# Order of ScalarE's exponential and its copy of transposed probabilities in an attention step

**Trace summary.** How to read it: one execution, slowest core, us unless ns; L and a number is a source line. 1 busy time by engine, 2 the same in 40 slices (tenths; PEclk the granted TensorE clock), 3 DMA queues, 4 the chain that set the end, 5 groups by cost and what they waited for, 6 DMA issues and landing times.

```text
span 2546.0 us, 45948 instructions
## 1 busy us (share of the span) xinstructions
PE 2300.0 (90%) x15044; PEld 1862.7 (73%) x15044; DVE 1403.1 (55%) x1981; ACT 948.5 (37%) x1596; POOL 1134.8 (45%) x751
## 2 busy tenths in 40 slices
PE   5999999997458999989999996899999999899899
PEld 3999999997248998979989994445445455354499
DVE  4789988898791013166555663344443444444523
ACT  4555656665351012233102331434433344244311
POOL 0798889988563214434545544222222222220221
PEclk7999999998769999989999998999999999999999
DMA  2222222222033121025332427999999999999312
GB/s 110 71 74 68 72 80 64 72 75 70 19 107 130 45 68 42 27 92 159 121 126 103 175 94 273 383 405 383 380 397 371 341 381 381 367 372 391 147 51 81
DMA packets 142255, 456.25 MB, mean 179 GB/s; under 512 B 27441, under 2 KB 36274, under 8 KB 141170
## 3 DMA queue, kind: packets, MB, share of 16 engines
q1 hardware_dynamic: 119762, 387.73, 41.7%
q0 software_dynamic: 19712, 55.03, 6.3%
q10 hardware_dynamic: 2592, 11.14, 1.1%
HBM read 399.78 MB, written 56.13 MB: 179 GB/s over the span
## 4 chain that ended last, share of the span: by engine, by line
PE 59%; POOL 12%; issue 9%; DVE 9%; DMA 6%; ACT 4%; SPq 1%; ACTq 0%; POOLq 0%; DVEq 0%
PE PS L507 10%; PE PS L509 10%; PE PS L508 10%; POOL ACC L1239 6%; PE PS L808 4%; PE PS L787 4%; PE PS L758 4%; DMA KV<-ck 3%; PE PS L741 3%; PE PS L825 3%; PE PS L515 2%; PE PS L720 2%; POOL WL L1212 2%; DMA KV<-cv 1%; POOL ACC L1235 1%
## 5 line engine op out<-in xcount | busy, mean ns | idle before, releaser
L1212 POOL TENSOR_TENSOR WL<-RAW,WH 128x1024 fp32r<-128x1024 f32 (+1 forms) x113 | 293.2, 2595 | 393.7 <-ACT WH L879 386.7
L1570 DVE SCALAR_TENSOR_TENSOR PS<-UX,CWT,PS 128x1024 f32<-128x1024 f32 (+1 forms) x672 | 466.3, 782 | 0.0
L540 PE MATMUL PS<-HH,WH 128*128 128x384 f32 (+1 forms) x1152 | 378.5, 329 | 20.7 <-DVE HL L1556 20.7
L542 PE MATMUL PS<-HH,WL 128*128 128x384 f32 (+1 forms) x1152 | 377.4, 328 | 0.0
L541 PE MATMUL PS<-HL,WH 128*128 128x384 f32 (+1 forms) x1152 | 377.2, 327 | 0.0
L1358 POOL DMA_DIRECT2D QI<-qX_scr x128 | 76.7, 606 | 509.3 <-PE PS L720 505.7
L1239 POOL TENSOR_TENSOR ACC<-ACC,PROD 128x1088 f32<-128x1088 f32 x112 | 284.6, 2541 | 31.3 <-ACT PROD L931 25.1
L507 PE MATMUL PS<-GH,WH 128*128 128x384 f32 (+1 forms) x768 | 256.4, 334 | 16.7 <-DVE KC L1641 10.1
L509 PE MATMUL PS<-GH,WL 128*128 128x384 f32 (+1 forms) x768 | 255.4, 333 | 0.0
L508 PE MATMUL PS<-GL,WH 128*128 128x384 f32 (+1 forms) x768 | 254.2, 331 | 0.0
L540 PEld LDWEIGHTS PS<-HH,WH 128*128 128x128 f32 x1152 | 217.3, 189 | 24.7 <-issue 13.7
(11 more groups left out here) (229 smaller groups left out, 4625.3 us busy)
## 6 DMA issues: line engine op xcount, KB each, us to landing
KV<-ck SPq DMA_DIRECT2D x256, 512.0 KB, 10.5
KV<-cv SPq DMA_DIRECT2D x256, 512.0 KB, 10.8
RAW<-wA SPq DMA_DIRECT2D x48, 512.0 KB, 3.5
RAW<-wB SPq DMA_DIRECT2D x33, 512.0 KB, 3.5
QI<-qX_scr POOLq DMA_DIRECT2D x192, 64.0 KB, 5.5
RAW<-wP SPq DMA_DIRECT2D x16, 640.0 KB, 3.9
zT_scr<-ZS ACTq DMA_DIRECT2D x16, 544.0 KB, 2.7
Z<-zT_scr SPq DMA_DIRECT2D x16, 544.0 KB, 3.6
```

The lines of the kernel that those rows point to most:

```text
L540: pe.matmul(out, WH[w][:, kk], HH[:, k, a:b], start=k == 0, stop=False)
L542: mm = pe.matmul(out, WL[w][:, kk], HH[:, k, a:b], start=False, stop=k == KD - 1)
L1212: pool.tensor_tensor(WL[s][:, 0:n], RAW[s][:, 0:n], WH[s][:, 0:n].bitcast(F32), ALU.subtract).then_inc(s_lo, 1)
L1570: i = dve.scalar_tensor_tensor(out=o, in0=x, scalar=w[:, j:j + 1], in1=o, op0=ALU.mult, op1=ALU.add)
```

**Starting point.**

| what | value |
|---|---|
| median of three runs | 2547.67 us (2546.33 to 2551.48) |
| profiled execution: time, span | 2547.7 us, 2546.0 us |
| busy over the span: PE, DVE, ACT, POOL | 2300.0, 1403.1, 948.5, 1134.8 us |
| 2000 to 2100 us: PE, DVE, ACT busy of 100 us | 96.41, 47.32, 39.47 us |
| 2000 to 2100 us: DMA share, rate | 1.01, 377 GB/s |

**Task.**

```python
def fox_attend(q, k, v, cq, ck, q_pos, k_pos):
    s = jnp.einsum('bqhd,bkhd->bhqk', q, k).astype(jnp.float32) * (HEAD_DIM ** -0.5)
    s = s + (jnp.transpose(cq, (0, 2, 1))[..., :, None] - jnp.transpose(ck, (0, 2, 1))[..., None, :])
    mask = k_pos[None, :] <= q_pos[:, None]
    s = jnp.where(mask, s, jnp.finfo(jnp.float32).min)
    p = jax.nn.softmax(s, axis=-1).astype(v.dtype)
    return jnp.einsum('bhqk,bkhd->bqhd', p, v)
...
    return (o * jax.nn.silu(z)) @ w_out
```

**Patch.** In each step of ScalarE's attention program the block that takes the exponential of step `t` is moved ahead of the block that copies the transposed probabilities of step `t - 1`. The waits, operands and sizes of both are the same.

```diff
                     if t == NG:
                         act.wait_ge(s_qn, b + 1)
                         act.activation(SC[:, PAST:PAST + RS], PS[:, 4, 0:RS], ACT.Copy).then_inc(s_sc, 1)
+                    if real:
+                        n = P * (item + 1)
+                        act.wait_ge(s_nm, 16 * b + t + 1)
+                        atleast(act, s_trp, evacs(b, t - 2) if started(b) or t > 1 else 0)
+                        act.activation(PP[hl][:, 0:n], PS[:, 2 * hl:2 * hl + 2, :].rearrange("p a n -> p (a n)")[:, 0:n],
+                                       ACT.Exp, bias=NMX[hl][:], accum_out=SMP[hl][:]).then_inc(s_p, 1)
                     if started(b) or t > 0:
...
                             act.activation(PT[tp % 2][:, a:e], PS[:, 5 + c, 0:e - a], ACT.Copy).then_inc(s_ev, 1)
                     if not real:
                         continue
-                    n = P * (item + 1)
-                    act.wait_ge(s_nm, 16 * b + t + 1)
-                    atleast(act, s_trp, evacs(b, t - 2) if started(b) or t > 1 else 0)
-                    act.activation(PP[hl][:, 0:n], PS[:, 2 * hl:2 * hl + 2, :].rearrange("p a n -> p (a n)")[:, 0:n],
-                                   ACT.Exp, bias=NMX[hl][:], accum_out=SMP[hl][:]).then_inc(s_p, 1)
```

**Predicted.** TensorE was taken to set the pace, with transfers close behind. Losses of about 3 us per head pair, some 21 us over seven, less a few us absorbed, left some 16 us: 2563 us, range 2547 to 2576.

**After the run.** New time over old: 1.0062, so slower.

The changed kernel takes 2564.57 us (median of 6 runs, 2562.92 to 2568.69), the kernel before 2548.87 us beside it (2545.09 to 2555.20): ratio 1.0062, 95% interval 1.0047 to 1.0078, 15.7 us slower. 2563 us had been predicted.

The account below looks back on a forecast made before the run.

Parts of the forecast that it names:

- 0.9 us in the step of 384 columns: TensorE already waits for the copy there; the output product was to move from 2026.27 to about 2027.2, 0.9 us lost.
- some 0.5 us in three others: Step of 896 columns: output product moves from 2016.00 to some 2016.5, 0.5 us lost; as much estimated in two similar steps.
- 0.1 to 0.35 us in four or five more: Estimated loss of 0.1 to 0.35 us in each of four or five other steps of a head pair.
- 3 us per head pair, 21 us in seven: Step losses together: about 3 us per head pair, some 21 us over the seven pairs with an output product.
- Small steps: Steps with small scores were to pass with nothing lost.
- An earlier exponential: Its gain, an earlier normalisation, was said to be wanted by TensorE only a step later.
- a return of a few us: Waits for keys and pauses at loop boundaries were to absorb delays: a few us back, some 16 us staying.
- The first half: Waits for keys absorb delays, giving back part of a few us.
- The second half: Pauses at loop boundaries absorb delays, giving back part of a few us.
- The other side: Transfers set the pace, delays vanish in their slack, earlier exponential smooths decode steps: about 2540 us; chance of faster 0.12.

**Why the prediction was right, and where a part of it was not.**

- **The cause.** The change made the kernel 15.7 us slower because the output product on TensorE, which writes over the PSUM bank of the transposed probabilities, waits for ScalarE to copy them out, and that copy now stands behind an exponential that waits for VectorE's maximum. TensorE's wait for this copy rose from 2.6 us in 7 places to 16.2 us in 29. With the maximum taken over 128 columns only, so that the exponential could start sooner, the changed order lost 6.1 us; the same shortening in the old order moved the time by 0.2 us.
- **Where it costs.** Forecast were 0.9 us in the step of 384 columns, some 0.5 us in three others, 0.1 to 0.35 us in four or five more. From output product to output product the steps grew by 0.75 us in that of 384 columns (step 8), by 0.63, 0.40 and 0.37 us (steps 2, 6 and 10), and by 0.08 to 0.20 us in five more. With the exponential first in those four steps alone the kernel lost 13.8 us, and each other step kept its old length. The 0.9 us was a little too much: in that step the copy starts 0.10 us before the exponential's sum has been read out (at 2028.92 us, the reading ends at 2028.83 + 0.19), and the half it needs takes some 0.5 us.
- **The sum.** Forecast were 3 us per head pair, 21 us in seven; measured 2.9 us per pair. The forecast's own terms add up to between 2.8 and 4.2 us, so the 3 us took their lower end. Small steps lost nothing, as forecast, and no step became shorter. An earlier exponential by itself brought TensorE nothing: with the short maximum in the old order, ScalarE's wait for the maximum fell from 13.9 to 2.1 us (1660 to 2380 us) and the kernel's time moved by 0.2 us.
- **What comes back.** Forecast was a return of a few us, from waits for keys and from the pauses at loop boundaries. The first half holds: time beyond the usual step lengths fell from 13.7 to 5.9 us. With half the cached bytes loaded, where no product waits for keys, the two orders stood 22.4 us apart instead of 15.7 us. The second half is wrong: the attention loop takes two head pairs per pass, and the two intervals between output products that lie over a loop boundary absorbed nothing and grew by 2.5 us in sum. So the forecast return of 5 us (21 less 16) and the net 5.3 us agree in part by luck: the waits gave back more than a few us, and the unforeseen loss took some of it away.
- **The other side.** It was held possible that the transfers set the pace, with their engines busy at nearly full share throughout. With half the bytes the DMA share fell to 0.64 and the step lengths stayed as they were; the old order gained 19.5 us, through the waits for keys that went and shorter pauses at the loop boundaries. With full load the queue that issues the transfers itself stood still for 140.2 us of 720 us until TensorE released a slot. So a full share here went with transfers that ran ahead of TensorE, and TensorE felt them only in a few waits and at the loop boundaries.
- The Trainium skill, page "Perfetto Trace Analysis", section "Optimizing Tensor Performance", advises that independent groups of matmuls rotate through PSUM banks, so that one group's evacuation overlaps the next one's work. Here transposes and output product share a bank, and the product waited up to 1.2 us for the copy. What a bank of its own for that product would save is not shown, as no such kernel was run.

**What to carry to other kernels.**

On an engine that works in program order, place first what is ready first, if the engine that sets the pace waits for it: here the copy cost nothing while it filled the wait for the maximum, and behind the exponential it ended later by the rest of that wait and the exponential's time. To price a reordering, take for each step the time at which the moved work would now end and compare it with the time at which its consumer reaches it; only the excess counts. A full DMA share does not show that transfers set the pace; look for who waits for them.

**What was not expected of the hardware.**

A wait for keys can cost more than its own length. In the kernel before TensorE waited 2.97 us for keys at 1680 us, and the decode product after it took 3.64 us. Behind a wait of 2.73 us at 1888 us it took the usual 1.92 us:

```profile
1680.35 0.58 PE L754 MATMUL PS<-CB,BCON 96*128 96x512 bf16 x1 [2.97 <-DMA KV<-ck]
1680.86 3.64 PE L758 MATMUL PS<-KV,QD 128*32 128x512 f32 x16
...
1888.45 0.38 PE L754 MATMUL PS<-CB,BCON 96*128 96x512 bf16 x1 [2.73 <-DMA KV<-ck]
1888.76 1.92 PE L758 MATMUL PS<-KV,QD 128*32 128x512 f32 x16
```

The windows of the kernel before (length, busy us of PE, PEld, DVE, ACT, POOL, then granted clock, DMA share, GB/s) show the granted clock behind the first wait, some us later, and around the second wait:

```profile
1680.30:1684.40 4.10, 4.05 (x17) 0.70 (x17) 0.56 (x1) 0.00 (x0) 0.00 (x0) 0.50 1.03 372
...
1688.00:1692.00 4.00, 4.00 (x28) 1.76 (x29) 2.07 (x4) 2.64 (x5) 1.77 (x3) 1.00 1.02 417
...
1885.70:1890.70 5.00, 2.27 (x19) 0.60 (x18) 1.33 (x4) 1.80 (x4) 1.07 (x2) 1.00 1.05 347
```

Behind the first wait the clock was at 0.50, the lower level of 1.2 GHz, and it was back at 1.00 some us later; around the second it stayed at 1.00. The interval between output products with the first wait was 11.31 us instead of 5.37 us, the one with the second 9.47 us instead of 6.60 us. Part of the first excess, 0.9 us, is older: the output product at its start already ran at the lower clock, after a wait of 1.24 us for keys. In all, 9.2 us of waits for keys stood for 13.7 us beyond the medians. Nearly all of the difference lies at the start of the stretch, where the clock fell: there 4.2 us of waits stood for some 8.4 us, later 5.0 us for some 5.5 us.

The interval between output products over a loop boundary depended on the traffic and on the order; over other changes of pair it takes 7.1 us. It was 17.7 us twice in the kernel before, and with half the bytes 13.7 and 14.4 us in the old order, 14.0 and 14.9 us in the changed one. In full-load kernels with the exponential first in step 0 it was 18.7 to 19.9 us (six intervals in three kernels), with the copy first there 17.1 to 18.7 us (six in three). About half of it is idle time of TensorE: 8.3 and 8.9 us before, 9.6 and 9.7 us after, so idle time makes up 2.1 us of the 2.5 us by which the sum grew. The clock fell in these pauses, too: two windows of the kernel before, then two of the kernel after, columns as above:

```profile
1968.60:1982.10 13.50, 7.12 (x42) 4.15 (x46) 2.73 (x10) 1.22 (x4) 1.58 (x3) 0.50 0.60 236
2176.80:2186.90 10.10, 5.95 (x34) 3.92 (x38) 2.73 (x10) 1.22 (x4) 0.42 (x1) 0.50 0.70 280
...
1969.90:1983.40 13.50, 7.36 (x42) 4.31 (x46) 2.63 (x10) 1.31 (x4) 1.83 (x3) 0.50 0.47 179
2181.50:2195.10 13.60, 6.34 (x38) 4.03 (x42) 2.63 (x10) 1.31 (x4) 0.80 (x1) 0.50 0.52 202
```

The waits name only "issue" for most of this idle time, which is time in which the engine waited for nothing that the profile shows. No run changed step 0 alone, so the cause of the difference between the orders stays open.
